# The last expert of each mixture layer by quarters of its output columns

**Profiler page.** One profiled execution on the slowest core, in us unless ns is written; L12 is line 12 of the kernel. 1 busy time (PEld: TensorE's weight loads), 2 busy tenths in 40 slices (PEclk: granted clock), 3 DMA queues, 4 the chain that ended last, 5 costly groups with the idle time before them and its releaser, 6 DMA issues.

```text
span 1631.2 us, 28282 instructions
## 1 busy us (share of the span) xinstructions
PE 1307.7 (80%) x12468; PEld 923.4 (57%) x12468; DVE 574.4 (35%) x879; ACT 455.1 (28%) x592; POOL 136.9 (8%) x169
## 2 busy tenths in 40 slices
PE   8999999999999987665565667999987556566564
PEld 7788889998989843232232224989843223232222
DVE  7994774765484520000000002594521000000001
ACT  5337654445555211010010012554311001010011
POOL 0210200000313000000000000304000000000000
PEclk9999999999999999889889899999999988988897
DMA  8334344545445999999999999336899999999997
GB/s 280 104 130 156 117 173 155 203 167 199 155 153 210 375 418 426 428 430 427 429 429 427 429 427 403 127 124 230 353 410 426 428 428 429 429 427 429 427 429 297
DMA packets 79502, 515.57 MB, mean 316 GB/s; under 512 B 6544, under 2 KB 6928, under 8 KB 54592
## 3 DMA queue, kind: packets, MB, share of 16 engines
q1 hardware_dynamic: 76000, 509.21, 76.6%
q0 software_dynamic: 912, 2.83, 0.5%
q10 hardware_dynamic: 2512, 2.36, 0.4%
HBM read 513.33 MB, written 1.05 MB: 315 GB/s over the span
## 4 chain that ended last, share of the span: by engine, by line
DMA 45%; PE 41%; DVE 9%; issue 2%; ACT 2%; SPq 1%; DVEq 0%; ACTq 0%
DMA board<-in_w_down 24%; DMA board<-in_w_gate 21%; PE dense L1771 8%; PE dense L1773 8%; PE dense L1772 8%; PE bank L2342 4%; PE bank L2372 2%; DVE ring_parts L1288 1%; DVE board L1574 1%; PE dense L2052 1%; DVE board L1565 1%; PE dense L1794 1%; PE bank L2165 1%; PE bank L2312 1%; ACT ring_parts L887 1%
## 5 line engine op out<-in xcount | busy, mean ns | idle before, releaser
L2342 PE MATMUL bank<-ring,board 128*32 128x256 f32 x2688 | 211.2, 466 | 150.8 <-DMA ring<-in_w_up 90.3
L2342 PEld LDWEIGHTS bank<-ring,board 128*32 128x32 f32 x2688 | 91.0, 125 | 264.6 <-DMA ring<-in_w_up 111.4
L1111 ACT ACTIVATE board<-bank 128x256 f32<-128x256 f32 x32 | 12.3, 384 | 734.2 <-PE bank L2342 734.2
L1684 DVE TENSOR_TENSOR board<-board,bank 128x256 f32<-128x256 f32 x32 | 13.5, 421 | 561.3 <-ACT board L1111 561.3
L1288 DVE TENSOR_TENSOR ring_parts<-ring,ring_parts 128x4096 fp32r<-128x4096 f32 (+1 forms) x41 | 173.0, 4223 | 83.9 <-ACT ring_parts L887 83.8
L887 ACT ACTIVATE ring_parts<-ring 128x4096 fp32r<-128x4096 f32 (+1 forms) x47 | 161.5, 3438 | 111.7 <-DMA ring<-in_w_in 29.7
L1771 PE MATMUL dense<-board_parts,ring_parts 128*128 128x256 f32 x624 | 179.4, 287 | 0.0
L1773 PE MATMUL dense<-board_parts,ring_parts 128*128 128x256 f32 x624 | 176.6, 283 | 0.0
L2342 PE MATMUL bank<-board 128*32 128x256 f32 x1408 | 107.0, 455 | 67.2 <-DMA board<-in_w_up 41.9
L1771 PEld LDWEIGHTS dense<-board_parts,ring_parts 128*128 128x128 f32 x624 | 119.7, 192 | 1.4 <-issue 1.1
L1773 PEld LDWEIGHTS dense<-board_parts,ring_parts 128*128 128x128 f32 x624 | 119.6, 192 | 0.0
(11 more groups left out here) (354 smaller groups left out, 2065.2 us busy)
## 6 DMA issues: line engine op xcount, KB each, us to landing
ring<-in_w_gate SPq DMA_DIRECT2D x44, 2048.0 KB, 40.7
ring<-in_w_up SPq DMA_DIRECT2D x40, 2048.0 KB, 41.8
ring<-in_w_down SPq DMA_DIRECT2D x40, 2048.0 KB, 40.9
board<-in_w_up SPq DMA_DIRECT2D x24, 2048.0 KB, 41.5
board<-in_w_gate SPq DMA_DIRECT2D x20, 2048.0 KB, 41.3
board<-in_w_down SPq DMA_DIRECT2D x20, 2048.0 KB, 40.5
ring<-in_w_in SPq DMA_DIRECT2D x18, 2048.0 KB, 8.1
ring<-in_even_w_in SPq DMA_DIRECT2D x9, 2048.0 KB, 8.1
```

Of the source, the lines that this page charges most:

```text
L2342: last = mm(o.rearrange("p (m b) -> p m b", b=2), xeT[:, 4 * (j // 2) + k, :], cols.rearrange("p (m r b) -> p r m b", r=2, b=2)[:, q % 2], ...
```

**Starting point.**

| | us |
|---|---|
| measured, median of 3 | 1632.86 (1631.97 to 1634.11) |
| profiled execution | 1633.48 |
| its span | 1631.2 |
| PE busy | 1307.7 (80%) |
| DVE busy | 574.4 (35%) |
| ACT busy | 455.1 (28%) |
| HBM read | 513.33 MB, mean 316 GB/s over the span |

**Computes.**

```python
def expert_choice_ffn(xn, w_router, w_gate, w_up, w_down):
    cap = CAPACITY_FACTOR * s // N_EXPERTS          # 32 tokens per expert
    affinity = softmax(xn @ w_router)
    gate, idx = lax.top_k(swapaxes(affinity, 1, 2), cap)
    xe = xn[idx]                                    # (16, 32, 1024)
    hid = silu(xe @ w_gate) * (xe @ w_up)           # (16, 32, 1024)
    ye = (hid @ w_down) * gate[..., None]
    return zeros(s, d).at[idx].add(ye)

for layer in range(2):
    h = h + hybrid_mixer(rms_norm(h, norm1_g[layer]), ...)
    h = h + expert_choice_ffn(rms_norm(h, norm2_g[layer]), ...)
return rms_norm(h, final_norm_g)
```

**Modification.** For the last expert of each layer the last 2 MB are now cut by columns: a piece holds all the hidden rows of that unit for 256 output columns, with four runs of 256 numbers (1 KB) per partition where there was one run of 1024 (4 KB). When a piece has landed TensorE finishes that quarter of the columns (`last_columns`), VectorE copies its 32 rows, two matmuls scatter it, one add of 128 x 512 puts it into both token tiles, and ScalarE squares it with a sum for each token tile and quarter. The eight sums are reduced on VectorE, and one root and one reciprocal serve both token tiles. At the end GpSimd multiplies token tile 1 by the gain and ScalarE by the reciprocal root, while VectorE does tile 0; the stores go half by half of the columns.

```diff
 # sync: the last unit of the last expert
-                            src = down[e, :, 1, n, :]
-                            dst = slot_mem(s)[:, n * FF:(n + 1) * FF]
+                            src = down[e, :, 1, :, 256 * n:256 * n + 256]
+                            dst = slot_mem(s).rearrange("p (r n) -> p r n", r=4)[:, :, 256 * n:256 * n + 256]
                             sp.dma_start(dst, src).then_inc(tail_in[n - 1] if n else landed[s], 16)
...
-            for i in range(NT):
-                for b in range(2):
+            for b in range(2):
+                for i, scaled in ((1, final_scaled), (0, final_done)):
                     half = slice(512 * b, 512 * b + 512)
-                    sp.wait_ge(final_done, 2 * i + b + 1)
+                    sp.wait_ge(scaled, b + 1)
                     sp.dma_start(out[i * P:(i + 1) * P, half], xs[:, i, half]).then_inc(out_sent, 16)
 # gpsimd
+            gp.wait_ge(row_in, 48)
+            for r in range(4):
+                gp.wait_ge(x_ready, 12 + r + 1)
+                cols = slice(256 * r, 256 * r + 256)
+                g.tensor_tensor(xs[:, 1, cols], x[:, 1, cols], row[:, cols], ALU.mult).then_inc(row_products, 1)
 # scalar
-                for i in range(NT):
-                    at = 6 + 6 * l + 2 * i
-                    rms_halves(i, x[:, i, :].rearrange("p (b n) -> p b n", b=2), (x_ready, at + 1), (x_ready, at + 2))
+                for r in range(4):
+                    act.wait_ge(x_ready, 6 + 6 * l + r + 1)
+                    if r:
+                        act.wait_ge(col_squares, 8 * l + 2 * r)
+                    for i in range(NT):
+                        s.activation(rtmp[:, 256 * i:256 * i + 256], x[:, i, 256 * r:256 * r + 256], ACT.Square,
+                                     accum_out=stat[:, 2, 4 * i + r:4 * i + r + 1]).then_inc(col_squares, 1)
+                act.wait_ge(ssq_ready, l + 1)
+                s.activation(std[:], ssq[:], ACT.Sqrt, scale=1.0 / D, bias=eps[:]).then_inc(std_ready, 1)
+            act.wait_ge(row_products, 4)
+            act.wait_ge(inverse_ready, 2)
+            for b in range(2):
+                half = slice(512 * b, 512 * b + 512)
+                s.activation(xs[:, 1, half], xs[:, 1, half], ACT.Copy, scale=rstd[:, 1:2]).then_inc(final_scaled, 1)
 # vector
-                expert_out(NE - 1)
-                for i in range(NT):
-                    for b in range(2):
-                        dve.wait_ge(*((sc_y, NE * (l + 1)) if i + b else (sc_first, l + 1)))
-                        tt(x[:, i, 512 * b:512 * b + 512].rearrange("p (r n) -> p r n", r=2),
-                           x[:, i, 512 * b:512 * b + 512].rearrange("p (r n) -> p r n", r=2),
-                           DP[b][:, :, 256 * i:256 * i + 256], ALU.add).then_inc(x_ready, 1)
+                def last_rows(r):
+                    dve.wait_ge(*((unit_done, MOE[l] + 6 * NE) if r == 3 else (down_cols, 3 * l + r + 1)))
+                    rows = slice(32 * r, 32 * r + 32)
+                    v.tensor_copy(ye[rows, :], WB[3][rows, 0:256]).then_inc(ye_cols, 1)
+                def add_columns(r):
+                    dve.wait_ge(sc_cols, 4 * l + r + 1)
+                    cols = slice(256 * r, 256 * r + 256)
+                    tt(x[:, :, cols], x[:, :, cols], DP[r // 2][:, r % 2, :].rearrange("p (i n) -> p i n", i=NT),
+                       ALU.add).then_inc(x_ready, 1)
+                last_rows(0)
+                for r in range(1, 4):
+                    last_rows(r)
+                    add_columns(r - 1)
+                add_columns(3)
+                dve.wait_ge(col_squares, 8 * (l + 1))
+                v.tensor_reduce(ssq[:], stat[:, 2, :].rearrange("p (i r) -> p i r", i=NT), X, ALU.add).then_inc(ssq_ready, 1)
+                count["std"] += 1
+                dve.wait_ge(std_ready, count["std"])
+                v.reciprocal(rstd[:], std[:]).then_inc(inverse_ready, 1)
...
-            for i in range(NT):
-                inverse(i)
-                for b in range(2):
-                    half = slice(512 * b, 512 * b + 512)
-                    stt(xs[:, i, half], x[:, i, half], rstd[:, i:i + 1], row[:, half], ALU.mult,
-                        ALU.mult).then_inc(final_done, 1)
+            for b in range(2):
+                half = slice(512 * b, 512 * b + 512)
+                stt(xs[:, 0, half], x[:, 0, half], rstd[:, 0:1], row[:, half], ALU.mult, ALU.mult).then_inc(final_done, 1)
 # tensor: new, called for the last expert in place of its last unit and its scatter
+                def last_columns(w):
+                    def scatter(r):
+                        pe.wait_ge(ye_cols, 4 * l + r + 1)
+                        rows = slice(32 * r, 32 * r + 32)
+                        for i in range(NT):
+                            last = mm(yb[r][:, 256 * i:256 * i + 256], wselT[rows, i, :], ye[rows, :], start=False,
+                                      stop=False, skip_group_check=True)
+                        last.then_inc(sc_cols, 1)
+                    for r in range(4):
+                        if r:
+                            pe.wait_ge(tail_in[r - 1], 16 * (l + 1))
+                        for qq in range(2):
+                            for b in range(2):
+                                at = (2 * qq + b) * FF + 256 * r
+                                q = 2 + qq
+                                last = mm(WB[3][32 * r:32 * r + 32, 0:256], hidT[:, b, 32 * q:32 * q + 32], w[:, at:at + 256],
+                                          start=False, stop=qq + b == 2, skip_group_check=True)
+                        last.then_inc(down_cols if r < 3 else unit_done, 1)
+                        if r:
+                            scatter(r - 1)
+                    scatter(3)
```

More of the change, by code:

```diff
@@ L571, in build @@
         ye_sb = sem("ye_sb")
-        sc_y = sem("sc_y")
         final_done = sem("final_done")
@@ L575, in build @@
         tail_in = [sem(f"tail_in{n}") for n in range(3)]
-        sc_first = sem("sc_first")
+        down_cols = sem("down_cols")
+        ye_cols = sem("ye_cols")
+        sc_cols = sem("sc_cols")
+        col_squares = sem("col_squares")
+        ssq_ready = sem("ssq_ready")
+        inverse_ready = sem("inverse_ready")
+        row_products = sem("row_products")
+        final_scaled = sem("final_scaled")
         mix_ps = sem("mix_ps")
@@ L1136, in inverse, with normalise @@
                 own.link(v.reciprocal(rstd[:, i:i + 1], std[:, i:i + 1]))
-            def normalise(i):
-                inverse(i)
+            def normalise(i, inverted=False):
+                if not inverted:
+                    inverse(i)
                 for b in range(2):
@@ L1714, in _ @@
                 hidden(NE - 1)
-                expert_out(NE - 1)
-                for i in range(NT):
-                    for b in range(2):
-                        dve.wait_ge(*((sc_y, NE * (l + 1)) if i + b else (sc_first, l + 1)))
-                        tt(x[:, i, 512 * b:512 * b + 512].rearrange("p (r n) -> p r n", r=2),
-                           x[:, i, 512 * b:512 * b + 512].rearrange("p (r n) -> p r n", r=2),
-                           DP[b][:, :, 256 * i:256 * i + 256], ALU.add).then_inc(x_ready, 1)
+                def last_rows(r):
[17 more added lines that the diff above has]
+                v.reciprocal(rstd[:], std[:]).then_inc(inverse_ready, 1)
+                dve.wait_ge(inverse_ready, l + 1)
+                dve.wait_ge(x_ready, 10 + 6 * l)
                 if l == 0:
@@ L1724, in _ @@
                     for i in range(NT):
-                        dve.wait_ge(x_ready, 8 + 2 * i)
-                        normalise(i)
+                        normalise(i, True)
                         for half in range(2):
@@ L1740, in _ @@
                                ALU.subtract).then_inc(xT_ready, 1)
-                else:
-                    dve.wait_ge(x_ready, 16)
             dve.wait_ge(row_in, 48)
-            for i in range(NT):
-                inverse(i)
-                for b in range(2):
-                    half = slice(512 * b, 512 * b + 512)
-                    stt(xs[:, i, half], x[:, i, half], rstd[:, i:i + 1], row[:, half], ALU.mult,
-                        ALU.mult).then_inc(final_done, 1)
+            for b in range(2):
+                half = slice(512 * b, 512 * b + 512)
+                stt(xs[:, 0, half], x[:, 0, half], rstd[:, 0:1], row[:, half], ALU.mult, ALU.mult).then_inc(final_done, 1)
         @block.tensor
@@ L2359, in expert @@
                         pe.wait_ge(ge_sb, one + 1)
-                    for j in range(2):
+                    for j in range(2 if more else 1):
                         halves = turn is None and j0 + 4 + j == HALVED
@@ L2367, in expert @@
                                     pe.wait_ge(half_in[qq], 16 * (l + 1))
-                                if not more and j == 1 and qq + b > 0:
-                                    pe.wait_ge(tail_in[2 * qq + b - 1], 16 * (l + 1))
```

(10 more changed lines are left out.)

**Effect.** Run time went up by 0.62%.

| | before | after |
|---|---|---|
| measured, us | 1632.88 | 1643.74 (1641.75 to 1644.25) |
| ratio to the kernel before | | 1.0062, 95% interval 1.0050 to 1.0074 |
| span of the profiled execution, us | 1631.2 | 1642.4 |
| PE busy, us | 1307.7 | 1330.2 |

The kernel is 0.6% slower. To see where, each layer's end is measured from a landmark: the first matmul that uses the last `w_up` unit of the last expert, which every kernel here starts when that unit lands.

The account below looks back on a forecast made before the run. The weights' transfer was taken to set the start of a serial tail in each layer. Gains of 2.85 and 1.1 us minus 1.8 for transfer gave 2.1, less a little for stores: 1630.9 us, range 1628.3 to 1633.6.

Parts of the forecast that it names:

- TensorE use up each quarter as it landed: Last weights of either layer: TensorE consumes each quarter on landing, so only a quarter of each step follows the last.
- four matmuls at 0.35 us: After the last landing: the last quarter's four down matmuls were forecast to take 0.35 us.
- copy plus two scatter matmuls at 0.85 us: After the last quarter's down matmuls: its copy and two scatter matmuls were forecast to take 0.85 us.
- the forecast had 4.7 us: Kernel end, after the last scatter: adds, narrow squares, reduce, root, reciprocal and one tile's two scalings, 4.7 us.
- The transfer was priced at 0.9 us per layer: Last 2 MB of each layer: 1 KB runs at about 350 GB/s land some 0.9 us later.
- a little: Kernel end: two stores that now end together take an unsized bit off the net gain of 2.1 us.

**Why the prediction was wrong.**

**The main cause.** The kernel got 11 us slower (1643.74 against 1632.88) because TensorE's work behind the last weights grew at the end of either layer: from the last packet of the weights to the last group of adds it took 2.9 us before and 7.9 us now in layer 1, and 3.0 and 7.9 in layer 0. Before, the four column quarters of the output lay in four 32-column groups of TensorE's array, and each step of the loop gave one matmul to every group, so four ran side by side: the four matmuls behind the last piece, eight records in the trace, took 0.64 us. With a quarter at a time all of them go to one group and run one after the other: eight records take 1.84 us in the chain of waits. Record by record, the traces show starts 7 ns apart in different groups and 216 to 220 ns apart in the same group. The quarter's scatter uses one 32-row group, 1.06 us for four records, where the whole scatter of 16 records took 1.17. Down matmuls and scatters take turns, so a quarter costs 2.9 us (its down matmuls start at 1627.83, the next quarter's at 1630.73). The landings no longer set the pace; TensorE does.

The Trainium skill, "TensorEngine Tiling (Array Packing)", section Key Properties, says that different tiles run in parallel and that a change of the tiling mode drains the engine. The trace agrees with both: 0.64 against 1.91 us for eight records, and the second scatter, whose data were copied by 1627.30, starts at 1629.68, when the down matmuls in front of it, begun at 1627.83, end; without a scatter between them, two quarters overlap (16 records in 2.78 us). No run tells a drain from another reason for which one shape waits for the other.

**The step that failed.** The prediction let TensorE use up each quarter as it landed, with no work queued from earlier quarters, and took four matmuls at 0.35 us and copy plus two scatter matmuls at 0.85 us after the last landing: prices of matmuls four side by side, scaled down by count. (The 0.35 is low even so, since the row of 0.64 us has eight records and these are four matmuls.) It thus put 1.2 us between the last landing and the end of the last scatter; it was 8.4 us (1625.9 to 1634.30), of which 4.8 had passed before the last quarter's down matmuls even began, at 1630.73. In another order, with all down matmuls ahead of the scatters, the kernel fell from 1.0062 to 1.0044 times the time before, and the chain up to the last scatter shortened by 3.8 us in layer 1.

**What was right.** From the end of the last scatter to the end of the scaling the forecast had 4.7 us; it was 4.2 (1634.30 to 1638.54), against 6.3 before. Counted from the last group of adds the gain is 1.5 us (4.8 against 6.3), and it holds only because the chain hides two of the four pairs of squares: with the new tail alone, the transfer and the matmuls being those of before, the same way took 6.9 us, and the ends of the layers became 2.4 and 2.1 us longer. The transfer was priced at 0.9 us per layer for runs of 1 KB; counted from the first matmul on the last `w_up` weights, the last packet came 0.8 us later in layer 0 and 0.7 in layer 1, and in the kernel before with those pieces alone the wait for the last piece ended 0.7 to 1.0 us later. With 4 KB runs again under the new matmuls the kernel took 1647.78 us, so the transfer is not the main cause. Nor is the tail: with the old tail put back under the new matmuls the kernel took 1640.01 us, still 1.0059 times the time before.

**What was missed beside it.** The two stores that end together were called "a little". The stores are issued before and after the change at:

```profile
1626.33 2.77 SPq L678 DMA_DIRECT2D out<-xs  x4
...
1637.94 1.82 SPq L684 DMA_DIRECT2D out<-xs  x4
```

From the end of the last scaling to the end of the span it took 3.9 us (1638.54 to 1642.4) against 2.45 before (1628.75 to 1631.2): all four stores are now issued from 1637.94 on and move at the same time, where before the first two were done when the last two began. That took the tail's 1.5 us back almost whole. In layer 0 one root for both token tiles makes tile 0 wait for tile 1: from the last group of adds to the first normalisation 3.39 us instead of 3.07.

**The sum**, in the profiled executions, counted from that same matmul. Layer 1: last packet 0.7 us later, matmuls and scatters 4.9 more (7.9 against 2.9), tail 1.5 less, stores 1.4 more: 5.5 us, as measured. Layer 0: last packet 0.8 us later, matmuls and scatters 4.9 more, tail 0.3 more: 6.1 us before rounding, as measured.

**What stays open.** How the 4.9 us divide between one group at a time and the turns is known in part: without turns 3.8 us of the chain in layer 1 went. A quarter spread over all four groups was not tried. A quarter's down matmuls also add into the same sums, and no run parts that from their sharing a group; the two scatter matmuls of a quarter write different columns, and their records start 215 ns apart as well. No single part put back gives the time back: the new tail with the old transfer and matmuls still took 1638.45 us, 7.3 over before. Of these, 4.5 lie at the ends of the layers, where the squares that the chain had hidden then stand behind the adds and the stores end together; the rest is not located. Some of the 4.9 us is clock: the 32 matmul records ahead of the chain ran in 3.42 us at a granted clock of 0.50 in the profiled execution of the change (at 1620.83), and in 1.93 us with the old tail put back, where the last scatter ended 1.2 us sooner in layer 0 and 0.8 in layer 1, counted as in the sum. Before, a slow clock there was hidden: in layer 0 the 64 records took 5.67 us and still waited 0.60 us for the last piece.

**What to carry to other kernels.**

The time of small matmuls that run side by side, divided by their count, is not the price of one of them: before splitting work by output, look which groups of the array each piece uses, and price a piece that stays in one group as a serial run (here 0.23 us a record against 0.08). Splitting a step by pieces keeps up with the landings only if a piece's work on the slowest engine is shorter than the gap between two of them; here it was 2.9 us against about 1.3. And results that are ready at the same time on two engines still share the way out: four stores together ended 3.9 us after the last scaling, two and two 2.45 us after it.

**What the runs showed of the hardware.**

Matmuls of one column quarter began while those of the quarter before them in program order still ran, when no scatter stood between: with all down matmuls together 32 records took 4.57 us, where four quarters one by one would take 7.6 (four times 1.91). The first record of the next quarter started 6 ns after the fifth record of the quarter before, ahead of its last three. With a scatter between them that was gone.

The clock made a part of one run's time. In the kernel before with the pieces by columns alone, 32 matmul records of the same shape took 3.60 us at a granted clock of 0.53 after an idle time of 3.38 us, and 1.93 us at 1.00 a few microseconds earlier, after an idle time of 0.47 us; in layer 0 they took 3.64 us at 0.50 after 3.88 us of idle time. So in either layer 1.7 us came on top of the wait for the last piece.
